# Reordering the beginning of a chunked RWKV-7 recurrence: which instructions stand before and behind the first block inverse

## The chip, the cores and the metric

The kernel runs on one core of a Trainium2 chip. The metric is the device time of one execution in microseconds; lower is better. The kernel before takes 1700.36 us (median of three runs, 1700.35 to 1701.86).

The core has a matrix engine (PE), a vector engine (DVE), an activation engine (ACT), a general engine (POOL) and a queue engine (SP) that only starts transfers. Each engine works through its own list of instructions in order, and semaphores tie the lists together. A transfer is started by an instruction in the list of SP, ACT or POOL and then runs on its own.

## The reference, cut to what matters

One layer of a streaming encoder for 512 prompt tokens and 8 streams of 16 tokens each, 640 tokens in all, width 1024: a mixer with a convolution branch and an RWKV-7 branch, cross attention, and a gated feed-forward part. The change touches only the recurrence of the RWKV-7 branch, with 16 heads of width 64:

```python
def step(S, inp):
    r_t, w_t, k_t, v_t, kk_t, a_t = inp
    sa = jnp.einsum('bhvk,bhk->bhv', S, -kk_t)
    S = (S * w_t[:, :, None, :] + sa[..., None] * (kk_t * a_t)[:, :, None, :]
         + v_t[..., None] * k_t[:, :, None, :])
    return S, jnp.einsum('bhvk,bhk->bhv', S, r_t)
...
bonus = jnp.sum(rh * kh * p["r_k"].astype(f32), -1, keepdims=True) * vh
```

## The kernel before, in words

**Tiling.** The tokens are cut into ten chunks of 64 (`C = 64`): eight of the prompt (`NCH = 8`), which follow one another through the state, and two that hold four streams each. A tile is two heads (128 partitions); eight tiles are worked on in two head groups, `g = 0` (tiles 0 to 3) and `g = 1` (tiles 4 to 7), the slices `gs[g]`. Within a chunk the recurrence is a linear system with a unit triangular 64x64 matrix per head. Its inverse is built from 16x16 diagonal blocks upward, in these steps:

- `scores_b(c)` on PE (all matmuls of the recurrence are recorded at L497) makes the scores of chunk c in PSUM, one group of 16 recorded matmuls per head group. `scores_b_in(c)` on DVE reads them: `ndt` (L862) is the score times the mask of the 16x16 diagonal blocks, `nd` (L865) folds it to 16 columns, and `scb` (L863) is the whole score with its triangular mask, which later matmuls need.
- Two chunks (2m and 2m+1, `e = 0, 1`) form pair m. `blocks_out` (L511) moves their diagonal blocks from `nd` to `blk` by 8 small transfers per chunk, so that every partition holds one block. On DVE `inverse_start`, `inverse_level` and `inverse_end` (L915 to L925) invert all blocks of the pair at once, in `inv`.
- `inverse_out` (L520) moves the inverses back, 8 transfers per chunk, to `xd`. `inverse_in` (L803) on ACT spreads them to the block-diagonal matrices `x2`.
- `level_t`, `level_4`, `level_5` (PE, with DVE's L930, L937, L944) double the block size twice. Then PE and ACT do the chunk's right side, solution, new state and outputs (`right_side`, `solve`, `new_state`, `outputs`).
- `scores_k(k)` (PE, masked on DVE at L871 to `sck`), `turn_bk(k)` and `turn_v(k)` (transposes on PE; copied by ACT at L769 to `bkd` and `vtd`) make the other operands of chunk k.

**Order.** Nothing is scheduled automatically: the order on each engine is the order of the Python code. `rec_pe`, `rec_act`, `rec_dve` and `rec_sp` are the four lists of the recurrence. After a start that treats chunks 0 to 3 and pair 0, a loop over k runs the steps above for chunk k, with the state steps of chunk k-1 between them, the inverse of a later pair on DVE (`pair_of = {0: 1, 1: 2, 3: 3, 5: 4}`), and in every second round the scores of chunks k+4 and k+5.

**The start, list by list.** PE: the bonus sums of the last tile (`head_sum`), then waits for the bonus rows to be finished (`bonus_low`), then `scores_b` of chunks 0 to 3, `scores_k(0)`, `turn_bk(0)`, `turn_v(0)`, `level_t(0, 0)`. DVE: the last preparation steps, a memset of `sd`, the low part of the bonus `bon48` (L1599), `scores_b_in` of chunks 0 to 3, memsets of `inv`, `scores_k_in(0)`, the inverse of pair 0. SP: `blocks_out` of chunks 0 and 2, then for chunk 0 the transfers of tiles 0 to 3 of `inverse_out`, then, once all 8 of chunk 0 have landed, those of chunk 1. ACT: the bonus copy (L1280), `blocks_out` of chunks 1 and 3, and then, in this order,

```python
bk_in(k)
...
value_in(k)
...
    inverse_out(act, 0, 0, range(4, 8))
    inverse_in(0)
inverse_in(k + 1)
```

with k = 0. The transfers of tiles 4 to 7 of chunk 0 are therefore started by ACT, behind its copies of `bkd` and `vtd`.

Later in SP's list `blocks_out` of pair 2 stands ahead of `inverse_out` of pair 1.

`INV_FIRST = 4` counts the four memsets of `inv` on the semaphore `inv_step`, and `nth(c, g) = 2 * c + g + 1` is the count that head group g of chunk c brings a semaphore to. The bank of PSUM for the scores of chunk c is `bank(g, 1 - c % 2)`, so chunk 2 overwrites the scores of chunk 0, and chunk 3 those of chunk 1.

## Time and profile before

| | |
|---|---|
| median of the runs | 1700.36 us |
| the profiled execution's own time | 1700.31 us |
| its span in the profile | 1698.6 us |
| PE busy | 1536.9 us, 90% |
| DVE busy | 840.7 us, 49% |
| ACT busy | 478.1 us, 28% |
| POOL busy | 558.2 us, 33% |
| the recurrence, from its first score matmul to the first matmul behind it | 528.38 to 764.00 us |

The span leaves out 1.7 us that lie around it. In the profile every engine has its rows of work with start and duration; the idle time ahead of a row is given with what ended it. Waits, chains and windows of time are other views of the same execution. Rows with a small q behind the engine (ACTq, SPq, DVEq) are the engine's instruction queue, such as the start of a transfer. PE, DVE and ACT overlap the ends of their rows a little, so the time from start to start counts. An average over the whole span hides what happens here: outside the recurrence PE is nearly always busy; at its beginning PE has pauses of several us.

### The profile page before, as it was taken

To read this page: it belongs to the slowest core of one execution; us is meant where nothing else is said; L and a number is where in the kernel's file an instruction comes from. 1 tells how busy PE (TensorE), PEld (TensorE's weight loads), DVE (VectorE), ACT (ScalarE), POOL (GpSimd) and SP (SyncE) were. 2 spreads that over 40 slices of the span, in tenths; PEclk is the share of its full clock that TensorE was granted. 3 is DMA by queue.
4 is the path that set the end of the run, shared out by engine and by line. 5 is a ranking of instruction groups with operands and counts; after the bars stand their busy time and mean duration, and the time that the engine had idled before them with its cause. 6 is when DMAs were issued, how large, how long until landed. Compare 5 with 4: busy or idle time off the path is not lost.

```text
span 1698.6 us, 34726 instructions
## 1 busy us (share of the span) xinstructions
PE 1536.9 (90%) x14052; PEld 1425.5 (84%) x14052; DVE 840.7 (49%) x1171; ACT 478.1 (28%) x734; POOL 558.2 (33%) x337
## 2 busy tenths in 40 slices
PE   6989999998875799988979999869999999999995
PEld 6889999997524799974779899529999999999995
DVE  5389999804498666446425750335522112211246
ACT  5222222224452133312122342422333112221221
POOL 2545553034452000001443203005544334433441
PEclk9999999999866799997799999879999999999997
DMA  4212226232300101214131352361222222222222
GB/s 150 75 50 74 74 74 88 74 116 101 120 0 7 18 14 16 64 44 161 37 148 62 124 174 74 155 260 62 73 75 74 74 75 74 74 74 74 74 79 82
DMA packets 75848, 141.00 MB, mean 83 GB/s; under 512 B 43329, under 2 KB 46017, under 8 KB 73713
## 3 DMA queue, kind: packets, MB, share of 16 engines
q1 hardware_dynamic: 71760, 134.30, 25.0%
q0 software_dynamic: 1280, 5.24, 0.8%
q8 instruction: 67, 1.10, 0.3%
q10 hardware_dynamic: 2720, 0.20, 0.1%
q14 instruction: 21, 0.16, 0.0%
HBM read 124.76 MB, written 12.99 MB: 81 GB/s over the span
## 4 chain that ended last, share of the span: by engine, by line
PE 30%; issue 18%; POOL 9%; DVE 6%; ACT 2%; DMA 1%; POOLq 0%; SPq 0%; ACTq 0%; DVEq 0%; PEldq 0%
PE ps L392 16%; PE ps L497 10%; POOL wlo L370 7%; POOL hdl L1867 2%; PE ps L2047 1%; DMA kc<-in_kc 1%; DVE ar L1628 1%; PE ps L2056 1%; PE ps L1974 1%; PE ps L1925 1%; DVE wlo L340 1%; PE ps L2074 0%; ACT pex L1348 0%; ACT whi L334 0%; PE ps L433 0%
## 5 line engine op out<-in xcount | busy, mean ns | idle before, releaser
L370 POOL TENSOR_TENSOR wlo<-raw,whi 128x1024 fp32r<-128x1024 f32 x150 | 384.1, 2561 | 557.6 <-ACT whi L359 557.2
L359 ACT ACTIVATE whi<-raw 128x1024 fp32r<-128x1024 f32 x158 | 166.7, 1055 | 284.7 <-PE ps L392 271.1
L392 PE MATMUL ps<-xnl,whi 128*128 128x320 f32 x672 | 154.7, 312 | 7.4 <-POOL xnl L461 6.1
L392 PE MATMUL ps<-fnl,whi 128*128 128x320 f32 x704 | 160.8, 309 | 0.0
L392 PE MATMUL ps<-fnh,wlo 128*128 128x320 f32 x704 | 160.4, 309 | 0.0
L392 PE MATMUL ps<-fnh,whi 128*128 128x320 f32 x704 | 160.3, 309 | 0.0
L392 PE MATMUL ps<-xnh,whi 128*128 128x320 f32 x672 | 153.8, 310 | 0.0
L392 PE MATMUL ps<-xnh,wlo 128*128 128x320 f32 x672 | 153.6, 310 | 0.0
L392 PEld LDWEIGHTS ps<-xnl,whi 128*128 128x128 f32 x672 | 113.0, 189 | 8.3 <-issue 6.4
L1472 DVE SCALAR_TENSOR_TENSOR acc<-up,vec,acc 128x512 f32<-128x512 f32 x240 | 118.3, 560 | 0.0
L392 PEld LDWEIGHTS ps<-fnl,whi 128*128 128x128 f32 x704 | 117.7, 188 | 0.3
L392 PEld LDWEIGHTS ps<-fnh,whi 128*128 128x128 f32 x704 | 117.8, 188 | 0.0
L392 PEld LDWEIGHTS ps<-fnh,wlo 128*128 128x128 f32 x704 | 117.7, 188 | 0.0
L392 PEld LDWEIGHTS ps<-xnh,whi 128*128 128x128 f32 x672 | 112.9, 189 | 0.0
L392 PEld LDWEIGHTS ps<-xnh,wlo 128*128 128x128 f32 x672 | 112.9, 189 | 0.0
L1667 DVE TENSOR_TENSOR ht<-ht,ps 128x640 f32 x40 | 32.9, 821 | 141.0 <-PE ps L392 141.0
L392 PE MATMUL ps<-hdl,whi 128*128 128x320 f32 x352 | 80.3, 309 | 1.2 <-POOL hdl L1867 1.2
L392 PE MATMUL ps<-hdh,wlo 128*128 128x320 f32 x352 | 80.2, 309 | 0.0
L392 PE MATMUL ps<-hdh,whi 128*128 128x320 f32 x352 | 80.2, 309 | 0.0
L1754 DVE TENSOR_TENSOR fgt<-ps,rstdc 128x640 f32<-128x640 f32 x22 | 18.1, 824 | 113.2 <-PE ps L392 113.0
L1829 POOL MEMSET erows<- 48x1024 f32 x1 | 0.9, 944 | 213.5 <-PE ps L497 213.5
L1760 DVE SCALAR_TENSOR_TENSOR fut<-ps,rstdc 128x640 f32<-128x640 f32 x22 | 18.1, 824 | 99.2 <-PE ps L392 99.2
(332 smaller groups left out, 3312.4 us busy)
## 6 DMA issues: line engine op xcount, KB each, us to landing
raw<-in_slots SPq DMA_DIRECT2D x174, 512.0 KB, 3.3
kc<-in_kc SPq DMA_DIRECT2D x4, 2048.0 KB, 8.9
vc<-in_vc SPq DMA_DIRECT2D x8, 1024.0 KB, 9.0
xin<-in_x SPq DMA_DIRECT2D x4, 640.0 KB, 7.4
tmp_g<-tmp POOLq DMA_DIRECT2D x8, 320.0 KB, 2.5
tmp_m<-pr POOLq DMA_DIRECT2D x8, 320.0 KB, 3.6
m1t<-tmp_m SPq DMA_DIRECT2D x1, 2560.0 KB, 11.8
t2t<-tmp_g SPq DMA_DIRECT2D x1, 2560.0 KB, 17.7
```

Of the source, the lines that this page charges most:

```text
L340: nc.vector.tensor_tensor(wlo[m % 2][:].rearrange("p a b -> p (a b)"), raw4[(m - MK) % 4][:], whi[m % 2][:].rearrange("p a b -> p (a b)"). ...
L359: nc.scalar.activation(whi[s][:].rearrange("p a b -> p (a b)"), raw[s][:], ACT.Copy).then_inc(S["w_hi"], 1)
L370: on.tensor_tensor(wlo[s][:].rearrange("p a b -> p (a b)"), raw[s][:], whi[s][:].rearrange("p a b -> p (a b)").bitcast(F32), ALU.subtract) ...
L392: last = nc.tensor.matmul(cut(ps[s], h, n), a[:, k, :], b[:, k, h * w:(h + 1) * w], start=(k == 0 and q == 0), stop=(k == k_tiles - 1 and ...
L497: last = nc.tensor.matmul(out[h], lhsT[h], rhs[h], start=start, stop=stop)
L1472: return nc.vector.scalar_tensor_tensor(out=dst, in0=src, scalar=v1("w_dw", tap + TAPS * j), in1=dst, op0=ALU.mult, op1=ALU.add)
L1628: nc.vector.scalar_tensor_tensor(out=y, in0=y, scalar=v1("ln_x_b", j), in1=bv[:], op0=ALU.add, op1=ALU.add)\
L1667: nc.vector.tensor_tensor(tile_of(ht, 2 * i + s), tile_of(ht, 2 * i + s), span(ps[s]), ALU.add)\
L1754: nc.vector.tensor_tensor(fgt[:], span(ps[0]), rstd3[:], ALU.mult).then_inc(psum_free[0], 1)
L1760: nc.vector.scalar_tensor_tensor(out=fut[:], in0=span(ps[1]), scalar=0.5, in1=rstd3[:], op0=ALU.mult, op1=ALU.mult)\
L1867: nc.gpsimd.tensor_tensor(tile_of(hdl, i), fhd[:], tile_of(hdh, i).bitcast(F32), ALU.subtract).then_inc(S["fhl_ready"], 1)
L1925: last = nc.tensor.matmul(cut(ps[3], h)[0:16, :], const("head_sum")[:, 16 * j:16 * j + 16], src[:, h * HALF:(h + 1) * HALF], start=(j == 0 ...
```

## The change

- DVE at the start takes for chunks 0 and 1 only the diagonal parts (`diagonal_in`: `ndt`, `nd`), then the masked tiles (`masked_in`: `scb`) of both, one memset of `inv`, then the diagonal parts of chunks 2 and 3. The masked tiles of chunks 2 and 3, the memset of `sd`, the low part of the bonus and `scores_k_in(0)` come behind the first inverse.
- PE waits for the bonus rows no longer before `scores_b(0)` but before `scores_k(0)`. The scores of chunks 2 and 3 wait for the memset of `inv`, which stands behind the masked tiles of chunks 0 and 1.
- `blocks_out` moves four tiles of one head group at a time: at the start SP those of group 0 of each chunk, ACT those of group 1; later SP both, one after the other, each with its own wait.
- In the loop `scores_b_in` does the masked tile first and then the diagonal part.

```diff
--- before.py
+++ after.py
@@ -501,12 +501,12 @@
 
             return bank(g, b)[:, 64 * p:64 * p + 64]
 
-        def blocks_out(eng, m, e, tiles=range(8)):
-
-            eng.wait_ge(S["nd_ready"], nth(2 * m + e, 1))
-            if m >= 2 and e == 0:
+        def blocks_out(eng, m, e, g):
+
+            eng.wait_ge(S["nd_ready"], nth(2 * m + e, g))
+            if m >= 2 and (e, g) == (0, 0):
                 eng.wait_ge(S["inv_step"], INV_FIRST + INV_STEPS * (m - 1))
-            for t in tiles:
+            for t in range(4 * g, 4 * g + 4):
                 p0 = 64 * e + 8 * t
                 eng.dma_start(blk[m % 2][p0:p0 + 8, :, :], nd[(2 * m + e) % 4][:, t, :]).then_inc(block_in[m % 2], 16)
 
@@ -522,20 +522,23 @@
 
         def rec_sp(sp):
 
-            blocks_out(sp, 0, 0)
-            blocks_out(sp, 1, 0)
+            for m in range(2):
+                for e in range(2):
+                    blocks_out(sp, m, e, 0)
             inverse_out(sp, 0, 0, range(4))
             sp.wait_ge(S["xd_in"], 128)
             inverse_out(sp, 0, 1)
-            blocks_out(sp, 2, 0)
-            blocks_out(sp, 2, 1)
+            for e in range(2):
+                for g in range(2):
+                    blocks_out(sp, 2, e, g)
             for m in range(1, CHUNKS // 2):
                 sp.wait_ge(S["xd_in"], 256 * m)
                 for e in range(2):
                     inverse_out(sp, m, e)
                 if 2 <= m < CHUNKS // 2 - 1:
                     for e in range(2):
-                        blocks_out(sp, m + 1, e)
+                        for g in range(2):
+                            blocks_out(sp, m + 1, e, g)
 
         def rec_pe(pe):
 
@@ -547,7 +550,7 @@
             def scores_b(c):
                 for g in range(2):
                     if c in (2, 3):
-                        w("nd_ready", nth(c - 2, g))
+                        w("inv_step", 1)
                     elif c >= 4 and c % 2 == 0:
                         w("bkt_in", nth(c - 4, g))
                     elif c >= 4:
@@ -716,6 +719,8 @@
 
             for c in range(4):
                 scores_b(c)
+            w("bonus_in", 1)
+            w("bonus_low", 1)
             for k in range(NCH + 1):
                 j = k - 1
                 scores_k(k)
@@ -810,8 +815,9 @@
                     copy(ysd[:, gs[g], :], v[:, :, 1, :])
                     copy(pad[:, gs[g], :], v[:, :, 0, :]).then_inc(S["ps_in"], 1)
 
-            blocks_out(act, 0, 1)
-            blocks_out(act, 1, 1)
+            for m in range(2):
+                for e in range(2):
+                    blocks_out(act, m, e, 1)
             for k in range(NCH + 1):
                 j = k - 1
                 if k:
@@ -854,16 +860,23 @@
             def step(l):
                 return b4(smk[:, l, :])
 
+            def diagonal_in(c, g):
+                w("scb_made", nth(c, g))
+                tt(ndt[:, gs[g], :], four(bank(g, 1 - c % 2)[:, :])[:, :, 0:64], b4(wmask[:, 128:192]), ALU.mult).then_inc(S["nd_part"], 1)
+                w("nd_part", nth(c, g))
+                nc.vector.tensor_reduce(out=nd[c % 4][:, gs[g], :], in_=ndt[:, gs[g], :].rearrange("p t (q c) -> p t c q", q=4),
+                                        op=ALU.add, axis=AX.X).then_inc(S["nd_ready"], 1)
+
+            def masked_in(c, g):
+                return tt(scb[c % 6][:, gs[g], :], four(bank(g, 1 - c % 2)[:, :]), mask(c), ALU.mult)
+
             def scores_b_in(c):
                 if c >= 4:
                     dve.wait_ge(block_in[c // 2 % 2], 256 * (c // 4))
                 for g in range(2):
                     w("scb_made", nth(c, g))
-                    tt(ndt[:, gs[g], :], four(bank(g, 1 - c % 2)[:, :])[:, :, 0:64], b4(wmask[:, 128:192]), ALU.mult).then_inc(S["nd_part"], 1)
-                    tt(scb[c % 6][:, gs[g], :], four(bank(g, 1 - c % 2)[:, :]), mask(c), ALU.mult)
-                    w("nd_part", nth(c, g))
-                    nc.vector.tensor_reduce(out=nd[c % 4][:, gs[g], :], in_=ndt[:, gs[g], :].rearrange("p t (q c) -> p t c q", q=4),
-                                            op=ALU.add, axis=AX.X).then_inc(S["nd_ready"], 1)
+                    masked_in(c, g)
+                    diagonal_in(c, g)
 
             def scores_k_in(k):
                 for g in range(2):
@@ -990,16 +1003,32 @@
                     w("ps_in", nth(j - NCH, g))
                     tt(ar[:, gs[g], 1, rows_of(j)], four(bank(g, 2)[:, 0:256]), ysd[:, gs[g], :], ALU.add).then_inc(S["y_in"], 1)
 
-            for c in range(4):
-                scores_b_in(c)
-            for i in range(2):
+            for c in range(2):
+                for g in range(2):
+                    diagonal_in(c, g)
+            for c in range(2):
+                for g in range(2):
+                    masked_in(c, g)
+            nc.vector.memset(inv[0][:], 0.0).then_inc(S["inv_step"], 1)
+            for c in range(2, 4):
+                for g in range(2):
+                    diagonal_in(c, g)
+            w("inv_step", 1)
+            nc.vector.memset(flat(inv[0])[:, 16:512:33], 1.0).then_inc(S["inv_step"], 1)
+            for i in range(1, 2):
                 nc.vector.memset(inv[i][:], 0.0).then_inc(S["inv_step"], 1)
                 w("inv_step", 2 * i + 1)
                 nc.vector.memset(flat(inv[i])[:, 16:512:33], 1.0).then_inc(S["inv_step"], 1)
-            scores_k_in(0)
             inverse_start(0)
             inverse_level(0, 4)
             inverse_end(0)
+            for c in range(2, 4):
+                for g in range(2):
+                    masked_in(c, g)
+            nc.vector.memset(sd[0][:], 0.0)
+            dve.wait_ge(S["bonus_in"], 1)
+            nc.vector.tensor_tensor(bon48[32:48, :], span(ps[3])[0:16, :], bon48[0:16, :].bitcast(F32), ALU.subtract).then_inc(S["bonus_low"], 1)
+            scores_k_in(0)
             pair_of = {0: 1, 1: 2, 3: 3, 5: 4}
             for k in range(NCH + 1):
                 j = k - 1
@@ -1593,10 +1622,6 @@
             dve.wait_ge(S["prep_pool"], 2 * DT)
             dve.wait_ge(S["prep_dve"], 7 * DT)
             dve.wait_ge(S["e_ready"], 4 * DT)
-            dve.wait_ge(S["bonus_ready"], 1)
-            dve.wait_ge(S["bonus_in"], 1)
-            nc.vector.memset(sd[0][:], 0.0)
-            nc.vector.tensor_tensor(bon48[32:48, :], span(ps[3])[0:16, :], bon48[0:16, :].bitcast(F32), ALU.subtract).then_inc(S["bonus_low"], 1)
             dve.wait_ge(S["mask_in"], 64)
             rec_dve(dve)
 
@@ -1958,8 +1983,6 @@
             pe.wait_ge(S["prep_dve"], 7 * (DT - 1) + 5)
             head_sum(DT - 1, p_rk[(DT - 1) % 2], S["bonus_ready"])
 
-            pe.wait_ge(S["bonus_in"], 1)
-            pe.wait_ge(S["bonus_low"], 1)
             pe.wait_ge(S["prep_dve"], 7 * DT)
             pe.wait_ge(S["prep_pool"], 2 * DT)
             pe.wait_ge(S["mask_in"], 64)
```

The order on DVE at the start, before the change. `bon` is the bonus, `sd_117` the first state, `nd_130` the diagonal blocks of chunk 0, `scb_110` its masked scores, `inv_143` the inverses of pair 0:

```order
L1598 MEMSET sd_117 128x512 [waits bonus_ready,e_ready,bonus_in,prep_dve,prep_pool]
L1599 TENSOR_TENSOR bon_65<-ps,bon_65 16x640
L862 TENSOR_TENSOR ndt<-ps,wmask 128x256 [waits scb_made,mask_in]
L863 TENSOR_TENSOR scb_110<-ps,wmask 128x512
L865 TENSOR_REDUCE nd_130<-ndt 128x64 [waits nd_part]
...
L865 TENSOR_REDUCE nd_137<-ndt 128x64 [waits nd_part]
L996 MEMSET inv_143 128x512
L998 MEMSET inv_143 128x16 [waits inv_step]
L996 MEMSET inv_144 128x512
L998 MEMSET inv_144 128x16 [waits inv_step]
L871 TENSOR_TENSOR sck_113<-ps,wmask 128x512 [waits sck_made] x2
L915 COPY inv_143<-blk_141 128x8 [waits inv_step,block_in0]
```

The order at the same place now:

```order
L865 TENSOR_TENSOR ndt<-ps,wmask 128x256 [waits mask_in,e_ready,scb_made,prep_dve,prep_pool]
L867 TENSOR_REDUCE nd_130<-ndt 128x64 [waits nd_part]
L865 TENSOR_TENSOR ndt<-ps,wmask 128x256 [waits scb_made]
L867 TENSOR_REDUCE nd_130<-ndt 128x64 [waits nd_part]
...
L867 TENSOR_REDUCE nd_131<-ndt 128x64 [waits nd_part]
L871 TENSOR_TENSOR scb_110<-ps,wmask 128x512 x2
L871 TENSOR_TENSOR scb_111<-ps,wmask 128x512 x2
L1012 MEMSET inv_143 128x512
L865 TENSOR_TENSOR ndt<-ps,wmask 128x256 [waits scb_made]
L867 TENSOR_REDUCE nd_136<-ndt 128x64 [waits nd_part]
```

The bonus and `sd` are gone from the head, and the reductions `nd` follow `ndt` at once, with a wait between them. The order on DVE around the first inverse now:

```order
L867 TENSOR_REDUCE nd_137<-ndt 128x64 [waits nd_part]
L1017 MEMSET inv_143 128x16 [waits inv_step]
L1019 MEMSET inv_144 128x512
L1021 MEMSET inv_144 128x16 [waits inv_step]
L928 COPY inv_143<-blk_141 128x8 [waits inv_step,block_in0]
...
L935 COPY inv_143<-inv_143 128x8x16 [waits inv_step]
L936 COPY inv_143<-inv_143 128x8x16
L871 TENSOR_TENSOR scb_112<-ps,wmask 128x512 [waits inv_step]
L871 TENSOR_TENSOR scb_112<-ps,wmask 128x512
L871 TENSOR_TENSOR scb_118<-ps,wmask 128x512 x2
L1028 MEMSET sd_117 128x512
L1030 TENSOR_TENSOR bon_65<-ps,bon_65 16x640 [waits bonus_in]
L884 TENSOR_TENSOR sck_113<-ps,wmask 128x512 [waits sck_made] x2
```

What stood ahead of the inverse (two of the four chunks' masked tiles, `sd`, the bonus, `sck_113`) stands behind it. The order on PE from the first scores to `level_t(0, 0)`, before (`ar,bt` are scores_b, `ar,kt` scores_k, `smk,vt` turn_v, `x_115` the matrices `x2` of chunk 0):

```order
L497 MATMUL ps<-ar,bt 64x128 [waits prep_pool,prep_dve,mask_in,bonus_low,bonus_in]
L497 MATMUL ps<-ar,bt 64x128 x31
L497 MATMUL ps<-ar,bt 64x128 [waits nd_ready]
...
L497 MATMUL ps<-ar,kt 64x128 [waits nd_ready]
L497 MATMUL ps<-ar,kt 64x128 x7
L497 MATMUL ps<-ar,kt 64x128 [waits nd_ready]
L497 MATMUL ps<-ar,kt 64x128 x7
L497 MATMUL ps<-smk,bt 64x64 [waits sck_in]
...
L497 MATMUL ps<-smk,vt 64x64 x16
L497 MATMUL ps<-x_115,scb_110 64x64 [waits nd_ready,x_made]
```

and now:

```order
L497 MATMUL ps<-ar,bt 64x128 [waits mask_in,prep_pool,prep_dve]
L497 MATMUL ps<-ar,bt 64x128 x31
L497 MATMUL ps<-ar,bt 64x128 [waits inv_step]
...
L497 MATMUL ps<-ar,kt 64x128 [waits nd_ready,bonus_low,bonus_in]
L497 MATMUL ps<-ar,kt 64x128 x7
L497 MATMUL ps<-ar,kt 64x128 [waits nd_ready]
L497 MATMUL ps<-ar,kt 64x128 x7
L497 MATMUL ps<-smk,bt 64x64 [waits sck_in]
...
L497 MATMUL ps<-smk,vt 64x64 x16
L497 MATMUL ps<-x_115,scb_110 64x64 [waits nd_ready,x_made]
```

The instructions keep their places; the waits for the bonus moved from the first scores to `scores_k(0)`, and `inv_step` took the place of `nd_ready`. The order on ACT at the start, before (`xd_132` is where the inverses of chunk 0 go):

```order
L511 DMA blk_141<-nd_131 8x16x16 [waits nd_ready,prep_pool,prep_dve]
L511 DMA blk_141<-nd_131 8x16x16 x7
L511 DMA blk_142<-nd_137 8x16x16 [waits nd_ready]
L511 DMA blk_142<-nd_137 8x16x16 x7
L769 ACTIVATE bkd_114<-ps 128x2x256 [waits bk_made] x2
L769 ACTIVATE vtd_116<-ps 128x256 [waits v_made] x2
L520 DMA xd_132<-inv_143 128x1x32 [waits inv_step]
L520 DMA xd_132<-inv_143 128x1x32 x3
L803 ACTIVATE x_115<-xd_132,cst 128x16x16 [waits xd_in]
L803 ACTIVATE x_115<-xd_132,cst 128x16x16 x3
```

and now:

```order
L511 DMA blk_141<-nd_130 8x16x16 [waits nd_ready,prep_pool,prep_dve]
L511 DMA blk_141<-nd_130 8x16x16 x3
L511 DMA blk_141<-nd_131 8x16x16 [waits nd_ready]
L511 DMA blk_141<-nd_131 8x16x16 x3
L511 DMA blk_142<-nd_136 8x16x16 [waits nd_ready]
L511 DMA blk_142<-nd_136 8x16x16 x3
L511 DMA blk_142<-nd_137 8x16x16 [waits nd_ready]
L511 DMA blk_142<-nd_137 8x16x16 x3
L774 ACTIVATE bkd_114<-ps 128x2x256 [waits bk_made] x2
L774 ACTIVATE vtd_116<-ps 128x256 [waits v_made] x2
L520 DMA xd_132<-inv_143 128x1x32 [waits inv_step]
L520 DMA xd_132<-inv_143 128x1x32 x3
```

On ACT only the transfers to `blk` are grouped anew; the copies of `bkd` and `vtd` with their waits for PE stand ahead of the transfers to `xd_132` in both.

## Rows read from the trace of the kernel before

**Rows 1.** Waits from 525 to 565 us: total us, times, longest us

```profile
ACT x L803 <- DMA xd<-inv: 10.7, 2, 5.9
PE ps L497 <- ACT x L803: 9.5, 1, 9.5
```

**Rows 2.** Chain that ended last, in order of time: start us, us, what

```profile
554.90 2.33 DMA xd<-inv
...
557.25 1.71 ACT x L803 x4
...
559.01 4.98 PE ps L497 x96
...
596.91 1.71 ACT x L803 x4
...
598.66 27.88 PE ps L497 x864
```

**Rows 3.** Timeline of ACT and its queue: start us, us, engine, line, operation

```profile
549.75 1.08 ACT L769 ACTIVATE bkd<-ps 128x512 f32<-128x512 f32 x2 [24.06 <-issue]
550.72 0.67 ACT L769 ACTIVATE vtd<-ps 128x256 f32<-128x256 f32 x2
552.64 2.97 ACTq L520 DMA_DIRECT2D xd<-inv  x4
```

**Rows 4.** Timeline of POOL, its last row before the recurrence

```profile
524.68 2.11 POOL L1826 TENSOR_TENSOR ar<-ar,p_e 128x640 f32<-128x640 f32 x1
```

**Rows 5.** Timeline of PE in the same stretch (brackets: idle before, releaser)

```profile
528.38 9.24 PE L497 MATMUL ps<-ar,bt 64*64 64x128 f32 x128 [3.42 <-DVE bon L1599]
...
544.12 1.12 PE L497 MATMUL ps<-smk,bt 64*64 64x64 f32 x16 [3.69 <-DVE sck L871]
...
547.58 1.92 PE L497 MATMUL ps<-smk,vt 64*64 64x64 f32 x32
```

**Rows 6.** Windows of PE: stretch, length, busy (x), clock share, DMA share, GB/s

```profile
528.40:532.60 4.20, 4.20 (x40) 0.50 0.01 4
532.60:540.40 7.80, 7.18 (x124) 1.00 0.12 12
540.40:544.10 3.70, 0.02 (x2) 0.83 0.22 22
544.10:549.50 5.40, 5.38 (x96) 0.50 0.20 18
```

**Rows 7.** Timeline of DVE, from the memset of sd to the first inverse's end

```profile
526.96 0.48 DVE L1598 MEMSET sd<- 128x512 f32 x1 [1.56 <-POOL ar L1826]
527.46 0.81 DVE L1599 TENSOR_TENSOR bon<-ps,bon 16x640 fp32r<-16x640 f32 x1
530.45 0.42 DVE L862 TENSOR_TENSOR ndt<-ps,wmask 128x256 f32<-128x256 f32 x1 [2.18 <-PE ps L497]
530.79 0.68 DVE L863 TENSOR_TENSOR scb<-ps,wmask 128x512 f32<-128x512 f32 x1
531.39 0.57 DVE L865 TENSOR_REDUCE nd<-ndt 128x64 f32<-128x256 f32 x1
...
545.42 0.17 DVE L915 COPY inv<-blk 128x8 f32<-128x8 f32 x1 [0.76 <-DMA blk<-nd]
...
552.29 0.26 DVE L923 COPY inv<-inv 128x128 f32<-128x128 f32 x1
```

**Rows 8.** Timeline of SP's queue, 530 to 600 us

```profile
571.07 12.87 SPq L511 DMA_DIRECT2D blk<-nd  x16
584.04 16.05 SPq L520 DMA_DIRECT2D xd<-inv  x21
```

**Rows 9.** Timeline of DVE, the diagonal blocks of chunk 5

```profile
576.80 0.57 DVE L865 TENSOR_REDUCE nd<-ndt 128x64 f32<-128x256 f32 x1
...
578.21 0.58 DVE L865 TENSOR_REDUCE nd<-ndt 128x64 f32<-128x256 f32 x1
```

**Rows 10.** Waits from 598 to 702 us: total us, times, longest us

```profile
PE ps L497 <- DVE td L930: 2.1, 2, 1.1
PE ps L497 <- ACT x L803: 1.0, 1, 1.0
```

## The prediction

> **What bounds the kernel now.** I read the waits from 525 to 565 us first, because the change touches only the beginning of the recurrence and what follows from it. They show one wait that matters: PE stands still for 9.5 us until ACT has made `x2` of chunk 0, and ACT waits 5.9 us for the transfers of the inverse [rows 1]. The chain of waits says the same with times: the last transfer of `inverse_out(0, 0)` lands, ACT spreads the inverses from 557.25, and PE begins `level_t(0, 0)` at 559.01 [rows 2]. From there the chain runs almost only through PE's matmuls. PE's waits for others between 598 and 702 us are 2.1 and 1.0 us [rows 10], so there is no slack in which a shift of 559.01 could disappear. What counts is when `level_t(0, 0)` starts.
>
> What has to be over for that? The timeline of ACT shows who starts the last four of the eight transfers: ACT itself, at 552.64, right after the inverse ends on DVE (552.29 + 0.26 = 552.55 [rows 7]). Ahead of them in ACT's list stand the copies of `bkd` and `vtd`, which were over at 550.72 + 0.67 = 551.39 [rows 3], 1.25 us before the inverse was ready. That cover of 1.25 us is all there is, and the change moves the things that feed these copies.
>
> **The head of the start.** PE now waits for POOL's last product instead of the bonus. POOL ends at 524.68 + 2.11 = 526.79 [rows 4]; PE took 0.11 us from the bonus (527.46 + 0.81 = 528.27) to its first matmul at 528.38 [rows 5, 7], so it starts at 526.9, 1.5 us earlier. DVE saw the first group of scores 2.07 us after PE's start (528.38 to 530.45). For the following groups the windows give the rate: 40 matmuls in 4.2 us at clock share 0.50 (1.2 GHz), 1.7 us for a group of 16, and the other 88 of the 128 in the remaining 5.0 us at 1.00 (2.4 GHz), 0.9 us for a group [rows 5, 6]. With the clock rising 4.2 us after the start as before, the fourth group is there at 526.9 + 2.1 + 1.7 + 1.3 + 0.9 = 532.9. A diagonal part costs 0.42 + 0.04 (the wait) + 0.57 = 1.03 us, so those of pair 0 are ready at 533.9.
>
> Then come four masked tiles at 0.60 each from start to start (530.79 to 531.39 [rows 7]), 2.4 us, and a memset of the size of `sd`, 0.5: 536.8. Only then may PE begin the scores of chunks 2 and 3, which ran without a pause before. PE has paused for 4 us. Before, a pause of 3.7 us brought the clock from 1.00 to 0.50 [rows 6], so I take these scores at 1.2 GHz until 4.2 us after their start at 536.9, 541.1: groups at 539.0, 540.7, 541.8 and 542.7. The last diagonal part ends at 543.7, the memsets of `inv` take 0.8 (one of 0.5 like that of `sd`, two tiny ones and gaps), and the inverse starts at 544.5 instead of 545.42 [rows 7], a gain of 0.9 us. If the clock stayed up it would be 542.4 (DVE bound by its four diagonal parts), if it stayed down throughout 545.9; so the gain lies between 3.0 and -0.5. The block transfers are no limit: those of pair 0 can start from 533.9 at the latest, four on each queue. At ACT's pace (four issues in 2.97 us) and with the landing time of the inverse's transfers, 2.33 us [rows 2, 3], they are in at 539.2.
>
> **What now stands behind the inverse.** It lasts 7.1 us (545.42 to 552.55) and ends at 551.6. Behind it DVE has four masked tiles (2.4), the memset of `sd` (0.5) and the bonus (0.8 and a gap): 3.8 us, to 555.4. Nothing covers them, because PE waits for the bonus ahead of `scores_k(0)`: everything in PE's list behind that wait stands still, `scores_k(0)`, the turns and `level_t(0, 0)`. PE starts at 555.5; two groups take 2.07 + 1.7, to 559.3, with DVE masking the first meanwhile and the second within 0.7 us, beside the first turn. The turns took 549.50 - 544.12 = 5.4 us at 1.2 GHz [rows 5, 6], so 2.7 at 2.4 GHz. With the clock rising 4.2 us after 555.5, that is 0.4 at the low clock and 2.5 at the high one, to 562.2; before, the clock did not rise in the 5.4 us of the turns, and without a rise they end at 564.7. I take 562.8. ACT copies the last `vtd` in 0.4 and is free at 563.3.
>
> Only then does ACT start its four transfers: 563.3 in place of 552.64, 10.7 us late, though the inverse has been ready since 551.6. SP's transfers of chunk 1 wait for all eight of chunk 0 and are late too, but their matrices are wanted only a round later. The way from ACT's first start to `level_t(0, 0)` (552.64 to 559.01, 6.4 us) stays, so that `level_t(0, 0)` begins at 569.7. Ends of this term: with the early inverse (-2.1) and the turns over at 562.2 (-0.6) 8.0, with the late inverse (+1.4) and no rise in the turns (+1.9) 14.0.
>
> **In the loop.** The diagonal part now waits between `ndt` and `nd` with nothing between them. Before, the operation behind `ndt` started 0.34 us after it, although `ndt` lasts 0.42 [rows 7]; with a wait I count 0.47, so 0.13 us for each of the 12 groups of chunks 4 to 9. Only the two groups of chunk 4 stand on the chain, where `level_5` is queued behind them on DVE: 0.3 us. The others lie beside PE's matmuls; without that cover they would cost 1.3 more. The Trainium skill ("VectorE: DVE Perf Modes", The DRAIN you can't avoid) says that the next operation waits for the pipeline to empty in any case and that a semaphore costs nothing extra; here the trace disagrees by these 0.08 us of overlap, and by the page the 0.3 would be zero and the time 1710.0.
>
> On SP, `blocks_out` of chunk 5 holds up the inverse of pair 1, which is started at 584.04 [rows 8]. Its first four transfers now wait only for head group 0, ready 1.4 us earlier (576.80 to 578.21 [rows 9]); less the added wait that is 1.3 us, and the inverse's transfers start that much sooner. PE waits 1.0 us for the matrices made from them before 598.66 [rows 2, 10]. That wait goes, a gain of 1.0; next behind it PE's own work is due. Bounds 0 and 1.0. The Trainium skill ("DMA: Bandwidth & Descriptors", Issuing engines are not separate DMA queues) says that starting transfers from several engines saves only the time of starting them, usually small against the transfer. Here starting is the large part, 12.87 us for 16 [rows 8] against 2.33 for a landing. By the page's "usually small" the 1.0 would be nil and the time 1711.3.
>
> **Sum.** +10.7 + 0.3 - 1.0 = +10.0 us. The profiled execution took 1700.31 us, 1.7 more than its span and 0.05 less than the median, so this is also the change against the median: 1710.3 us. With the ends of the terms together, 8.0 - 1.0 = +7.0 (1707.3) to 14.0 + 0.3 = +14.3 (1714.6).
>
> **The rivals.**
> - The early head wins. The turns and copies of chunk 0 would have to be over before the inverse; then `level_t(0, 0)` comes 0.9 us earlier and the SP gain adds 1.0: 1698.4, or 1696.3 with the early inverse. For it speaks that the 9.5 us wait of PE follows the inverse. It decides on one point, whether ACT is past `vtd` by 551.6; against it, DVE's bonus, on which PE waits, comes after that by construction. 4%.
> - The delay is absorbed downstream, to within 3.4 us (about 1703). DVE has 7 us of idle time here that the new work could fill. But the new work fills it in the wrong place, ahead of ACT's transfers, and PE's later waits are far smaller than the delay [rows 10]. 4%.
> - The same mechanism with the clock at its kindest, scores of chunks 2 and 3 and the turns mostly at 2.4 GHz: 1707.3. A pause of 4 us against one of 3.7 that lost the clock speaks against it. 15%.
> - The same with the clock never rising in the turns, as it did not before: +1.9, 1712.2, with the late inverse 1714.6. 17%.
> - The forecast proper, 1709 to 1711.5: 60%.
>
> Slower is all but the first two: 0.92; the same (within 0.2%, 3.4 us, about what a measurement of this kernel can tell from no change) 0.04; faster 0.04. The range leaves out the two low cases and the extreme of the high one: 1706.8 to 1713.8.
>
> **What the profile would show.** Right: PE's first score matmul at 526.9; a pause of PE of about 4 us before the scores of chunk 2; the inverse starting near 544.5; DVE's bonus near 554.5 and PE's `ar,kt` matmuls right behind it; ACT's four transfers of `xd` starting near 563 while those of SP start near 552; the wait of PE for `x` growing beyond 559 to about 569.7; PE's 1.0 us wait in round 2 gone. Wrong: ACT starting its transfers before 557, or a shift at `level_t(0, 0)` that is not found again at the first matmul behind the recurrence (764.00 before).

## The result

The changed kernel takes 1713.30 us (median of four runs, 1711.49 to 1715.55) against 1700.36 us before: ratio 1.0067, 95% interval 1.0053 to 1.0082. With more runs beside each other it was 1713.33 against 1701.13 us, ratio 1.0071 (1.0056 to 1.0086). It is slower by 12 to 13 us as the medians go, and by 9 to 15 us as the intervals of the ratio go; forecast were 10.0 us, with a range up to 13.5. The rerun was expected to lie 10 to 11 us above the kernel before, with 13 us or more as its rival, and it lies 12.2 above, between the two.

All profiles below are read against one mark, the end of POOL's last product (524.68 + 2.11 = 526.79 in [rows 4]), because code that no kernel here changes takes a different time ahead of it in every execution. In the profiled execution of the changed kernel, 1715.55 us, the slowest of its four, this mark is at 531.91, 5.1 us late. The timeline of POOL there:

```profile
530.39 1.52 POOL L1851 TENSOR_TENSOR ar<-ar,p_e 128x640 f32<-128x640 f32 x1
```

In the second profile of the same kernel it is at 524.25 + 2.11 = 526.36, 0.4 us earlier than before the change, so those 5.1 us are no part of the change:

```profile
524.25 2.11 POOL L1851 TENSOR_TENSOR ar<-ar,p_e 128x640 f32<-128x640 f32 x1
```

The timeline of ACT and its queue after the change answers to [rows 3]. The copies now end just before ACT's transfers start, and ACT's 35.65 us of idle time in front of them ended with PE's turns:

```profile
566.32 0.60 ACT L774 ACTIVATE bkd<-ps 128x512 f32<-128x512 f32 x1 [35.65 <-PE ps L497]
567.33 0.60 ACT L774 ACTIVATE bkd<-ps 128x512 f32<-128x512 f32 x1 [0.41 <-PE ps L497]
567.82 0.82 ACT L774 ACTIVATE vtd<-ps 128x256 f32<-128x256 f32 x2
568.26 2.63 ACTq L520 DMA_DIRECT2D xd<-inv  x4
572.29 1.70 ACT L808 ACTIVATE x<-xd,cst 128x256 f32<-128x256 f32 x4 [3.65 <-DMA xd<-inv]
```

SP had started its half of the same transfers 10.3 us before (timeline of SP's queue; the 19.46 us of this row are mostly the wait for ACT's four):

```profile
557.94 19.46 SPq L520 DMA_DIRECT2D xd<-inv  x12
```

On DVE (answering to [rows 7]) the inverse runs from 550.75 to 557.85, and masked tiles, `sd` and bonus follow it; the masking of the key scores waits for PE, which had waited for the bonus:

```profile
541.97 0.48 DVE L1012 MEMSET inv<- 128x512 f32 x1
544.52 0.42 DVE L865 TENSOR_TENSOR ndt<-ps,wmask 128x256 f32<-128x256 f32 x1 [2.07 <-PE ps L497]
544.98 0.58 DVE L867 TENSOR_REDUCE nd<-ndt 128x64 f32<-128x256 f32 x1
...
550.75 0.17 DVE L928 COPY inv<-blk 128x8 f32<-128x8 f32 x1
...
557.59 0.26 DVE L936 COPY inv<-inv 128x128 f32<-128x128 f32 x1
558.00 2.48 DVE L871 TENSOR_TENSOR scb<-ps,wmask 128x512 f32<-128x512 f32 x4 [0.15 <-DVEq L938]
560.54 0.48 DVE L1028 MEMSET sd<- 128x512 f32 x1
561.04 0.81 DVE L1030 TENSOR_TENSOR bon<-ps,bon 16x640 fp32r<-16x640 f32 x1
563.97 0.69 DVE L884 TENSOR_TENSOR sck<-ps,wmask 128x512 f32<-128x512 f32 x1 [2.11 <-PE ps L497]
```

The timeline of PE (answering to [rows 5]; the idle time of the third row is the wait for the bonus, though the view calls it issue):

```profile
532.01 6.42 PE L497 MATMUL ps<-ar,bt 64*64 64x128 f32 x64 [2.08 <-issue]
542.50 6.30 PE L497 MATMUL ps<-ar,bt 64*64 64x128 f32 x64 [4.07 <-DVE inv L1012]
561.96 3.39 PE L497 MATMUL ps<-ar,kt 64*64 64x128 f32 x32 [13.15 <-issue]
...
574.05 1.97 PE L497 MATMUL ps<-x,scb 64*64 64x64 f32 x32 [5.84 <-ACT x L808]
```

and PE's clock in windows of the same stretch (answering to [rows 6]):

```profile
538.40:542.50 4.10, 0.04 (x2) 0.82 0.22 22
542.50:548.80 6.30, 6.30 (x64) 0.58 0.09 9
561.96:564.90 2.94, 2.94 (x28) 0.50 0.02 6
...
565.00:568.20 3.20, 3.20 (x102) 1.00 0.00 0
574.00:578.30 4.30, 4.25 (x80) 0.50 0.16 29
```

### The profile page after: what moved, and what is told of

The parts are those of the page before. It is cut to its first block, busy times and chain, and to the rows that moved or that the text cites. A ratio compares the mean times of both kernels' runs of the same rounds, so it can differ in the third digit from the quotient of the medians.

```text
span 1713.9 us, 34725 instructions
## 1 busy us (share of the span) xinstructions
PE 1543.9 (90%) x14052; PEld 1433.2 (84%) x14052; DVE 842.8 (49%) x1171; ACT 478.6 (28%) x734; POOL 554.9 (32%) x337
## 4 chain that ended last, share of the span: by engine, by line
PE 54%; issue 20%; POOL 11%; DVE 9%; ACT 4%; DMA 1%; POOLq 0%; ACTq 0%; DVEq 0%; SPq 0%; PEldq 0%
PE ps L392 36%; PE ps L497 11%; POOL wlo L370 8%; POOL hdl L1892 2%; PE ps L1950 2%; PE ps L2070 1%; DMA kc<-in_kc 1%; DVE ar L1653 1%; DVE p_L L1600 1%; PE ps L1978 1%; PE ps L1997 1%; PE ps L2079 1%; DVE wlo L340 1%; PE ps L1969 1%; DVE ar L1619 0%
## 5 line engine op out<-in xcount | busy, mean ns | idle before, releaser
L1779 DVE TENSOR_TENSOR fgt<-ps,rstdc 128x640 f32<-128x640 f32 x22 | 18.1, 825 | 113.2 <-PE ps L392 113.0
L1785 DVE SCALAR_TENSOR_TENSOR fut<-ps,rstdc 128x640 f32<-128x640 f32 x22 | 18.1, 825 | 99.2 <-PE ps L392 99.2
```

Source lines behind the costliest of these rows:

```text
L1779: nc.vector.tensor_tensor(fgt[:], span(ps[0]), rstd3[:], ALU.mult).then_inc(psum_free[0], 1)
L1785: nc.vector.scalar_tensor_tensor(out=fut[:], in0=span(ps[1]), scalar=0.5, in1=rstd3[:], op0=ALU.mult, op1=ALU.mult)\
```

## The experiments

Times in this table are us after the end of POOL's last product, each from one profile; the last columns are the median and the ratio to the kernel before in the same job. "ACT starts" is ACT's first transfer of `xd`, "level 0" and "level 2" are the first matmuls of `level_t` of chunks 0 and 2, "end" is the first matmul behind the recurrence.

| kernel | inverse starts | ACT starts | level 0 | level 2 | end | median | ratio, 95% interval |
|---|---|---|---|---|---|---|---|
| before | 18.6 | 25.9 | 32.2 | 71.9 | 237.2 | 1700.4 to 1701.8 | 1 |
| changed | 18.8 | 36.4 | 42.1 | 80.9 | 247.5 | 1713.30 | 1.0067 (1.0053, 1.0082) |
| changed, again | 19.0 | 36.6 | 42.4 | 81.2 | 248.2 | 1713.33 | 1.0071 (1.0056, 1.0086) |
| e1_transfers_ahead | 18.1 | 25.3 | 36.7 | 73.0 | 239.6 | 1702.30 | 1.0003 (0.9994, 1.0013) |
| e5_sp_starts_all | 18.7 | none | 38.2 | 77.0 | 244.1 | 1707.54 | 1.0041 (1.0028, 1.0053) |
| e4_bonus_keys_behind | 16.6 | 32.2 | 38.0 | 78.3 | 244.0 | 1708.03 | 1.0036 (1.0023, 1.0049) |
| e2_split_only | 17.8 | 25.0 | 31.4 | 70.4 | 236.7 | 1699.94 | 0.9986 (0.9978, 0.9995) |
| e3_loop_only | 17.9 | 25.1 | 31.5 | 71.2 | 237.5 | 1704.03 | 1.0018 (1.0008, 1.0028) |
| e3_again | 18.3 | 25.6 | 31.9 | 71.7 | 240.0 | 1702.06 | 1.0007 (0.9996, 1.0018) |
| v1_head_and_act | 15.0 | 22.2 | 28.7 | 64.6 | 226.9 | 1693.88 | 0.9965 (0.9951, 0.9980) |
| v2_second_inverse_early | 14.9 | 22.1 | 28.7 | 64.1 | 229.5 | 1693.82 | 0.9953 (0.9938, 0.9969) |
| v3_blocks_by_pool | 15.3 | 22.5 | 29.0 | 63.3 | 228.5 | 1692.41 | 0.9948 (0.9934, 0.9962) |

Over these twelve profiles the code ahead of the mark, the same in all, took 525.9 to 531.9 us (528.5 at most without the first profile of the changed kernel), and the code behind the recurrence 934.4 to 937.3 us. Twenty-nine runs of the kernel before in one job spread over 1698.02 to 1704.92 us. So differences of one or two us are read from the table's marks and not from medians. The way to the end mark differs by the clock in its last part. From the first `level_4` of chunk 3 to the `level_5` of chunk 7 (both on DVE) every kernel here takes 77.9 to 78.2 us. From there to the end mark, with the same work, the profiles take 62.1 to 63.0 us where PE's mean clock share is 0.95 (before, e3_loop_only, e4, v2, v3), 63.4 to 64.2 where it is 0.92 (changed, changed again, e1, e2, e3_again, e5), and 59.3 where it is 1.00 (v1). e3_loop_only and e3_again are one kernel and lie in different groups, so the share changes between executions of the same code. The two stretches before the change, then after it (windows of PE):

```profile
623.76:701.65 77.89, 75.78 (x2424) 1.00 0.13 24
701.65:764.00 62.35, 55.45 (x1329) 0.95 0.20 55
```

```profile
637.87:715.75 77.88, 75.77 (x2424) 1.00 0.13 23
715.75:779.37 63.62, 56.76 (x1328) 0.92 0.21 56
```

**The transfers ahead of ACT's copies** (in the changed kernel):

```diff
             for k in range(NCH + 1):
                 j = k - 1
                 if k:
                     right_side_in(j, 2)
+                if k == 0:
+                    inverse_out(act, 0, 0, range(4, 8))
+                    inverse_in(0)
                 bk_in(k)
...
                 if k:
                     outputs_in(j)
-                else:
-                    inverse_out(act, 0, 0, range(4, 8))
-                    inverse_in(0)
                 inverse_in(k + 1)
```

> The changed kernel with one edit: in ACT's list the four transfers of the first inverses and the spreading of chunk 0 stand ahead of the copies of bkd and vtd of chunk 0. Theory (ACT's transfers are held by its copies, and behind them PE's turns are the next limit): ACT starts its transfers with SP's, x2 is ready about 6.4 us after the inverse, at the time at which the turns still run; level_t(0, 0) then starts at the end of the turns, 568.2 instead of 574.05 in the frame of the profile after, so 5.8 us less: 1707.5 us. Rival A (ACT's place in the queue is the whole loss): level_t(0, 0) follows 6.4 us behind the inverse, 9.7 us less, 1703.6 us. Rival B (the loss is DVE's work behind the inverse, whatever ACT does): no change, 1713.3 us.

ACT starts with SP, `x2` is ready at 558.38 + 1.71, and `level_t(0, 0)` waits for the end of the turns instead, 36.7 us after the mark in place of 42.1. The gain up to there is 5.4 us of the 5.8 expected, so rival B is out, and rival A (31.7 us, 6.4 behind the end of the inverse) is out as well. ACT's timeline and PE's in this kernel:

```profile
553.82 2.96 ACTq L520 DMA_DIRECT2D xd<-inv  x4
558.38 1.71 ACT L808 ACTIVATE x<-xd,cst 128x256 f32<-128x256 f32 x4 [31.11 <-DMA xd<-inv]
563.25 0.60 ACT L774 ACTIVATE bkd<-ps 128x512 f32<-128x512 f32 x1 [3.17 <-PE ps L497]
```

```profile
564.31 1.11 PE L497 MATMUL ps<-smk,vt 64*64 64x64 f32 x32
565.24 1.11 PE L497 MATMUL ps<-x,scb 64*64 64x64 f32 x32
```

The median fell by 11 us, not 5.8. Of the rest the profile shows 2.5 us: because `level_t` follows the turns without a pause, its first 4.3 us run at clock share 1.00, where the changed kernel has 0.50 (last row of its windows above), and the way from level 0 to level 2 shrinks from 38.8 to 36.3. The window of PE here:

```profile
565.20:569.50 4.30, 4.00 (x126) 1.00 0.01 4
```

What is left of the 11 us (about 3) is not found in the recurrence, whose end mark comes 7.9 and 8.6 us earlier than in the two profiles of the changed kernel; where it comes from stays open. That the median nearly equals rival A's number is then no support for rival A, whose place for level 0 was not seen.

**SP starts all eight transfers** (in the changed kernel):

```diff
-            inverse_out(sp, 0, 0, range(4))
+            inverse_out(sp, 0, 0)
...
-                    inverse_out(act, 0, 0, range(4, 8))
                     inverse_in(0)
```

> The changed kernel with one edit: SP starts all eight transfers of the inverses of chunk 0, ACT none; ACT's spreading (inverse_in) stays behind its copies of bkd and vtd. Theory (two things stand behind the copies, the start and flight of the transfers and the spreading, and they add up): the transfers are in long before the copies end, ACT spreads right behind the last vtd, 36.4 us after POOL's last product, and level_t(0, 0) starts at 38.2 instead of 42.1 to 42.4: 4 us less than the changed kernel, 1709 us. Rival A (only the start of the transfers matters, the spreading is free): as with the transfers and the spreading ahead, 36.7, and 1703 us. Rival B (not ACT's start but the transfers' landing through a shared queue holds the matrices): 42, no change.

Level 0 is at 38.2, as expected to the tenth. The spreading begins 0.72 us after ACT's last pair of copies began and waits for no transfer (ACT's timeline; no idle time in the last row):

```profile
561.68 0.82 ACT L774 ACTIVATE vtd<-ps 128x256 f32<-128x256 f32 x2
562.40 1.69 ACT L808 ACTIVATE x<-xd,cst 128x256 f32<-128x256 f32 x4
```

So the 9.9 us by which the changed kernel's level 0 is late fall into three parts (to within 0.7 us, by which the starts of the inverse differ): 3.9 are the start and flight of ACT's four transfers, 1.5 more (38.2 to 36.7) the spreading behind the copies, and 4.5 (36.7 to 32.2) are PE's turns themselves, which the change moved behind the bonus.

**Only bonus and keys behind the inverse** (in the kernel before):

```diff
-            scores_k_in(0)
             inverse_start(0)
             inverse_level(0, 4)
             inverse_end(0)
+            nc.vector.memset(sd[0][:], 0.0)
+            dve.wait_ge(S["bonus_in"], 1)
+            nc.vector.tensor_tensor(bon48[32:48, :], ...).then_inc(S["bonus_low"], 1)
+            scores_k_in(0)
```

and PE's waits for `bonus_in` and `bonus_low` from before `scores_b(0)` to before `scores_k(0)`, as in the change.

> The kernel before with only the bonus, the memset of sd and scores_k_in(0) moved behind the first inverse and PE's wait for the bonus moved to scores_k(0); masked tiles, diagonal parts and block transfers as before. Theory (what counts is that the feeding of ACT's copies moves behind the inverse): the inverse starts about 1.5 us earlier, then bonus, scores_k and turns take about 8.8 us, so ACT's transfers start about 7.3 us later than before: 1707.6 us (to 1710.0 with PE at 1.2 GHz throughout). Rival (the masked tiles of chunks 2 and 3 behind the inverse are the main loss, this part is hidden): within 2 us of 1700.4.

The inverse starts 2.0 us earlier, and still level 0 comes 5.8 us late. This part alone makes more than half of the loss, and it does so with the masked tiles where they were; the rival is out. ACT started its transfers 6.4 us late, 0.9 less than expected: 0.5 of it because the inverse starts 2.0 and not 1.5 us earlier, 0.3 because the way from its end to ACT's start takes 8.5 us and not 8.8. The turns take 3.3 us in it (555.60 to 558.94), against 5.4 before.

**Only the transfers split** (in the kernel before): `blocks_out` and its callers as in the change, everything else as before.

> The kernel before with only the block transfers split by head group (start and loop), all orders on DVE, PE and the rest of ACT as before. Theory: the transfers of the inverse of pair 1 start about 1.4 us earlier on SP and PE's 1.0 us wait ahead of round 2 goes; the first inverse's wait for its blocks (0.76 us) goes too: 1.0 to 1.8 us less, 1698.6 to 1699.4 us. Rival (starting transfers is small against the transfer, nothing is gained): 1700.4 us, PE's wait stays at 1.0 us.

The median is 1.9 us lower (ratio 0.9986, 0.9978 to 0.9995), the only one of the parts run alone that gains. The first inverse starts 0.8 us earlier, and the way from level 0 to level 2 is 0.6 us shorter. PE's wait for the spread matrices ahead of round 2 is gone: from 590 to 606 us the waits of PE hold a single row, for another operation.

```profile
PE ps L497 <- DVE td L934: 1.1, 1, 1.1
```

**Only the order in the loop** (in the kernel before), run in two jobs:

```diff
-                    tt(ndt...)
-                    tt(scb...)
+                    if c >= 4:
+                        tt(scb...)
+                    tt(ndt...)
+                    if c < 4:
+                        tt(scb...)
```

> The kernel before with only the order in the loop changed (chunks 4 to 9): masked tile first, then the diagonal part. Theory: nd starts 0.46 us after ndt instead of 0.94 with the masked tile between, the pair of groups of chunk 4 costs 0.3 us more on the chain, the others nothing: 1700.7 us. Rival A (the wait costs nothing): 1700.4 us and level_5 of chunk 0 not later. Rival B (it costs in all 12 groups): 1702.0 us.

> The kernel before with only the loop's order changed (masked tile first in chunks 4 to 9), once more: its first median was 2.2 us above the kernel before while its profile showed a recurrence only 0.3 us longer. Theory (0.3 us on the chain, the rest spread between executions): 0 to 1 us above the kernel before in this job, recurrence 237.2 to 238 us. Rival (the added wait costs in all 12 groups or elsewhere): again 2 us above.

The medians lie 2.2 and 0.9 us above the kernel before; the first is clear of its interval, the second is not. The 0.3 us is there in PE's wait for the `level_5` of chunk 0, which is queued on DVE behind the two groups of chunk 4: 3.32 to 3.33 us in the four kernels with the old order (before, e2, e4, v1) and 3.58 to 3.59 in the six profiles with the new one. (v2 and v3 have other work on DVE there.) So rival A is out. The timelines of PE before and after the change:

```profile
571.43 3.68 PE L497 MATMUL ps<-ar,bt 64*64 64x128 f32 x32 [3.32 <-DVE x L944]
```

```profile
586.85 3.68 PE L497 MATMUL ps<-ar,bt 64*64 64x128 f32 x32 [3.59 <-DVE x L957]
```

Rival B, a cost in all 12 groups, is not seen: from level 2 to the first `level_4` of chunk 3, where the groups of chunks 6 and 7 lie, both orders take 25.1 us at clock share 1.00, and the stretch behind it, with those of chunks 8 and 9, is the 77.9 us of above. The rest of the late end marks is clock. e3_again loses 1.5 us right behind level 2, where the share is 0.94 after a wait of 2.05 us for `x`, and 1.4 us in the last stretch. Chunk 5 is a place that the theory left out. Where the transfers are not split, the spread matrices set level 2, and PE's wait for them is 1.72 and 2.05 us in these two profiles against 1.03 before: PE's work from level 0 was shorter there (shares of 0.95 and 0.92 against 0.86), and level 2 came no earlier after level 0. How much of that wait the added waits of chunk 5's groups make, and why the first median is 2.2 us higher, stays open.

**Three versions from the findings** (on the kernel before). The first has the split transfers; the memsets of `sd` and `inv` in DVE's idle time before the first scores; diagonal parts and masked tiles as before, ahead of the inverse; bonus and `scores_k_in(0)` behind it; and two edits of order:

```diff
 # rec_pe, k = 0
                     turn_bk(k)
+                    w("bonus_in", 1)
+                    w("bonus_low", 1)
                     turn_v(k)
 # rec_act
+                if k == 0:
+                    inverse_out(act, 0, 0, range(4, 8))
+                    inverse_in(0)
                 bk_in(k)
```

> A version built from the findings, on the kernel before: block transfers split by head group; the memsets of sd and inv in DVE's idle time before the first scores; diagonal parts and masked tiles in the old order and all ahead of the inverse; only scores_k_in(0) and the bonus behind it, PE's wait for the bonus ahead of turn_v(0); in ACT's list the transfers and the spreading of the first inverses ahead of the copies of bkd and vtd. Theory: counted from POOL's last product, the inverse starts at 14.2 us (before: 18.6) and ends at 21.3, level_t(0, 0) starts at 27.8 (before: 32.2), the turns are over by then and PE's clock is up, which takes 2 us more from the round behind it, and the split takes 0.7: about 7 us less than the kernel before, 1694 us. Rival (PE's turns end later than the matrices are there and set level_t(0, 0)): 29 to 30, 4 to 5 us less in all, 1697 us. Rival on the other side (ACT's copies behind the spreading now hold scores of chunk 4): no gain or slower.

1693.88 us, ratio 0.9965: the 7 us were there (7.3 by the medians, 6 by the ratio), 3.5 of them up to level 0 and 3.8 from there to level 2. At the end mark this profile is 10.4 us ahead, 3 of them from its last stretch, which had the clock at 1.00 throughout; those are luck of this execution as far as the other profiles show. Level 0 came 0.9 us later than the theory had it, since the inverse starts at 15.0 and not 14.2; it is not set by the turns, as the rival had it, because PE still waits 1.45 us for the matrices when they are over:

```profile
552.05 1.10 PE L497 MATMUL ps<-smk,vt 64*64 64x64 f32 x32
554.59 1.15 PE L497 MATMUL ps<-x,scb 64*64 64x64 f32 x32 [1.45 <-ACT x L808]
```

The second version moves `inverse_start(1)` and `inverse_level(1, 4)` from round 0 into DVE's idle time ahead of `level_t(0, 0)`:

```diff
+            inverse_start(1)
+            inverse_level(1, 4)
             pair_of = {0: 1, 1: 2, 3: 3, 5: 4}
...
-                if m:
+                if m and k:
```

> The version before with one edit more: the first two levels of the inverse of pair 1 in DVE's idle time ahead of level_t(0, 0) instead of inside round 0. Theory (round 0 is bound by DVE from level_4 on, where PE waits 3.3 us for level_5): 3.6 us of DVE work leave the chain, about 3 us less than v1, 1691 us, and level_t(0, 0) is not later. Rival (the levels do not fit the gap and push td of level_t(0, 0) back): level_5 of chunk 0 comes no earlier against POOL's last product, same time as v1.

PE's wait for `level_5` halved, from 3.33 to 1.63 us (the rows of v1 and of v2), and ACT's `rhsd` of chunk 0, which followed level 0 by 17.1 us in v1, follows it by 13.8.

```profile
565.37 3.61 PE L497 MATMUL ps<-ar,bt 64*64 64x128 f32 x32 [3.33 <-DVE x L950]
```

```profile
565.45 1.96 PE L497 MATMUL ps<-ar,bt 64*64 64x128 f32 x32 [1.63 <-DVE x L950]
```

But level 2 is only 0.5 us earlier (64.1 against 64.6), and the median is where it was. Of the gain 1.1 us turned into a wait for the spread matrices, and so for SP's queue, in which the inverses of pair 1 stand behind the block transfers of chunk 5; 1.2 more are two new waits of PE for DVE's `nd`. The third version has POOL start those:

```diff
-            for e in range(2):
-                for g in range(2):
-                    blocks_out(sp, 2, e, g)
+            for g in range(2):
+                blocks_out(sp, 2, 0, g)
...
 # POOL, behind its last product
+            for g in range(2):
+                await_(pool, S["nd_ready"], nth(5, g))
+                await_(pool, S["inv_step"], INV_FIRST + INV_STEPS)
+                for t in range(4 * g, 4 * g + 4):
+                    pool.dma_start(blk[0][64 + 8 * t:72 + 8 * t, :, :], nd[1][:, t, :]).then_inc(S["block_pool"], 16)
```

> The version with the second inverse early, with one edit more: the eight block transfers of chunk 5 are started by POOL instead of SP, so that SP's transfers of the inverses of pair 1 no longer stand behind them. Theory (in the version before this one the 3.4 us won in round 0 were given back to SP's queue, PE waits for the spread matrices ahead of round 2): from level_t(0, 0) to level_t(0) of chunk 2 33 us instead of 35.8, 1691 us. Rival (POOL starts a transfer more slowly, and the inverse of pair 2 waits for its blocks on DVE, ahead of level_5 of chunk 1): no gain or 2 us slower, 1694 to 1696 us.

Level 2 follows level 0 by 34.3 us instead of v2's 35.4 (the 35.8 of the expectation rests on a misread mark); 33 were expected. PE's wait for `x` ahead of round 2, 1.1 us in v2, is gone; the two waits for `nd`, 1.3 us, are still there. The median is 1692.41 us, 8.2 below the kernel before beside it. Its interval overlaps that of v2, so v3 over v2 is not shown by the time; all three are faster than both kernels of the case.

## Why the prediction was right, step by step

- **Head, PE starts 1.5 us earlier: right.** First score matmul 0.10 us after POOL's product, against 1.59 before.
- **The inverse starts 0.9 us earlier: wrong, it starts 0.2 us later.** The pause was foreseen (4.07 us) and the clock did fall. The mis-sized part is when it rose again: I let it rise 4.2 us after the start of the scores of chunks 2 and 3. The rows above give a mean share of 0.58 over 6.3 us, so 1.0 us at 1.00, and a rise 5.3 us after the start; the first burst took 6.42 us and came out alike. A rise 1.1 to 1.4 us late costs half of that, 0.5 to 0.7 us for each of the two bursts, which is nearly the whole difference of 1.1 us; up to 0.2 of it is a slip in the sum, which gives the third group of the second burst 1.1 us where it gives that of the first 1.3. It stayed within the ends given (3.0 to -0.5).
- **3.8 us of work behind the inverse, then the wait for the bonus: right.** Inverse's end to PE's `ar,kt`: 557.85 to 561.96, 4.1 us (3.9 forecast).
- **Turns: right in kind, 1.1 us too long.** From PE's first key scores to their end 6.25 us against 7.3, because the clock rose 3.0 us after PE had begun (0.50 up to 564.90 in the windows above) and not 4.2, and in the turns it was at 1.00. Part of the 7.3 was a choice between two sums, 6.7 and 9.2.
- **ACT's transfers start 10.7 us late: 10.5** (36.4 against 25.9), the two errors above cancelling (+1.1 and -1.1), which is luck. From ACT's start to level 0 it took 5.8 us instead of the 6.4 of before; 0.3 of that lies in starting the four (2.63 us against 2.97), when SP had no transfers of its own to start. Level 0 is 9.9 us late, 10.7 forecast. e5 and e1 show that ACT's list is the larger part of it, and e4 that moving the bonus and the keys alone brings about 5.8 of it.
- **Loop, +0.3 and -1.0: right.** In the first profile of the changed kernel everything on ACT from 557 us on stands 15.04 us later than before, and from the `rhsd` of chunk 0 on 15.34; `ndt` to `nd` takes 0.46 us from start to start (544.52 to 544.98), not 0.34 or less. By round 2 it is 14.1, 1.2 us less. So the wait costs what the trace of before said. The Trainium skill ("VectorE: DVE Perf Modes", The DRAIN you can't avoid) states that a semaphore costs nothing extra from a chain of copies that it measured, and that does not hold for these rows; the prediction overlooked that the same section lets an operation that is not held start earlier, and the 0.34 us of before fit that. The 12.87 us of SP in [rows 8], which the prediction took as the price of 16 starts, hold a wait as well: the row begins at 571.07, and the blocks of chunk 5's second group were ready only at 578.21 + 0.58 = 578.79. In v3, where SP starts eight with nothing to wait for, they take 5.21 us. The gain of the split does not hang on that price.
- **What the sum lacked.** The change itself costs 9.0 and 9.3 us in the two profiles, read at level 2 and again at the `level_5` of chunk 7, where +10.0 was forecast: in the first of them ACT's start came 0.2 us earlier than forecast, the way from there to level 0 was 0.6 us shorter, and the loop gave 0.2 us more. The end mark is 10.3 and 11.0 us late, because the last stretch took 1.3 and 1.7 us longer at clock share 0.92 against 0.95, a difference in the share that the two profiles of e3 show as well. The medians are 12.2 and 12.9 us higher. What they have beyond the end marks, 1 to 3 us, stays open.
- **The rivals.** The early head did not win, and nothing downstream absorbed the loss: it is there at the end of the recurrence. The clock's kindest and worst cases were both off, in opposite places: late in the scores, early in the turns. The median of 1713.30 us lies 0.5 us inside the range, outside the 1709 to 1711.5 us that I gave 60%, and between the two numbers of the rival in which the clock never rises in the turns (1712.2 and 1714.6). That rival did not happen, since the turns ran at 1.00; that its number fits is chance.

## What to carry to other kernels

Before work is moved behind something slow, read for each engine what is next in its list there. Here half of the transfers on the critical path were started by an engine whose two copies ahead of it had 1.25 us to spare, and moving the source of those copies behind the inverse, together with 4 us of other work, cost 10 us. When a gain vanishes, compare marks counted from a common point: of v2's 3.4 us only 0.5 were left at level 2, and PE's waits name where 2.3 of them went, 1.1 in a queue that only starts transfers.

## What the runs showed that I had not expected

The same code ahead of the recurrence took between 525.9 and 531.9 us in twelve profiles, and the code behind it between 934.4 and 937.3, so a single profile can be 5 us off without any change. The last 60 us of the recurrence, which no kernel here changes, took 59.3 to 64.2 us, in the order of PE's clock share (1.00 to 0.92). A start of four transfers on ACT took 2.63 us where SP had nothing to start at the time and 2.96 to 3.06 us where it had. And the small matmuls here gained from running on without a pause: the way from level 0 to level 2 was 2.5 us shorter when `level_t` followed the turns directly, at clock share 0.95 against 0.85.
